# Three of the second prompts' short filters on TensorE instead of VectorE

**Profile.** The page is one execution under the profiler, slowest core; times in us unless marked ns, Lnnn a source line. Parts: engine busy times, 40 slices in busy tenths (PEclk is TensorE's granted clock), DMA queues, the critical chain, the costliest instruction groups (busy, mean ns, idle before and its releaser), DMA issues.

```text
span 999.0 us, 15583 instructions; the slowest of 8 cores (993.5 to 999.0 us)
## 1 busy us (share of the span) xinstructions
PE 923.1 (92%) x5074; PEld 449.0 (45%) x5074; DVE 530.3 (53%) x1105; ACT 395.9 (40%) x696; POOL 85.5 (9%) x107
## 2 busy tenths in 40 slices
PE   4659998999789789999997999999999999999996
PEld 1224454354334336554553444444444444444485
DVE  5882756888786686445684655532122222222234
ACT  3774667441660343554537444332113111131112
POOL 5723100000010101000000200200000000000000
PEclk9868999999999989999999999999999999999999
DMA  9991671290097634972230897699410002100023
GB/s 168 228 156 57 143 181 41 53 193 1 2 126 106 84 45 70 143 101 69 75 128 11 155 206 146 139 171 167 72 53 11 32 27 69 43 11 33 32 69 111
DMA packets 76071, 93.10 MB, mean 93 GB/s; under 512 B 3192, under 2 KB 54072, under 8 KB 75738
## 3 DMA queue, kind: packets, MB, share of 16 engines
q0 software_dynamic: 47952, 45.88, 32.8%
q1 hardware_dynamic: 28042, 46.23, 15.1%
HBM read 123.29 MB, written 14.68 MB: 138 GB/s over the span
## 4 chain that ended last, share of the span: by engine, by line
PE 77%; DVE 11%; ACT 5%; issue 4%; DMA 2%; DVEq 0%; ACTq 0%; SPq 0%; POOLq 0%
PE ps L851 23%; PE ps L862 8%; PE ps L805 7%; PE ps L543 6%; PE ps L686 5%; PE ps L871 4%; PE ps L832 4%; PE ps L679 3%; PE ps L821 3%; PE ps L519 2%; DMA arena<-w_ada 1%; PE ps L618 1%; DVE arena L1360 1%; DVE arena L1235 1%; DVE arena L1390 1%
## 5 line engine op out<-in xcount | busy, mean ns | idle before, releaser
L851 PE MATMUL ps<-arena 128*128 128x512 bf16 x1056 | 228.9, 379 | 0.0
L851 PEld LDWEIGHTS ps<-arena 128*128 128x128 bf16 x1056 | 103.3, 98 | 125.6 <-issue 1.7
L1625 DVE TENSOR_TENSOR arena<-ps,arena 128x512 bf16<-128x512 f32 x66 | 45.7, 692 | 165.0 <-PE ps L851 165.0
L1153 ACT ACTIVATE arena<-ps 128x512 f32<-128x512 f32 x66 | 39.3, 595 | 145.9 <-PE ps L851 145.5
L543 PE MATMUL ps<-arena 128*128 128x512 bf16 x352 | 86.1, 393 | 8.0 <-ACT arena L988 7.8
L805 PE MATMUL ps<-arena 128*128 128x512 bf16 x384 | 89.2, 383 | 0.0
L862 PE MATMUL ps<-arena 128*128 128x512 bf16 x352 | 76.3, 379 | 0.0
L1142 ACT ACTIVATE arena<-arena 128x512 f32<-128x512 f32 x40 | 25.2, 630 | 110.5 <-DVE arena L1601 96.3
L686 PE MATMUL ps<-arena 128*128 128x512 bf16 x288 | 68.8, 389 | 0.0
L1601 DVE SCALAR_TENSOR_TENSOR arena<-ps,sm,arena 128x512 f32<-128x512 f32 x40 | 30.0, 749 | 69.3 <-PE ps L862 57.6
L805 PEld LDWEIGHTS ps<-arena 128*128 128x128 bf16 x384 | 37.6, 99 | 44.5 <-issue 2.8
(11 more groups left out here) (229 smaller groups left out, 1317.6 us busy)
## 6 DMA issues: line engine op xcount, KB each, us to landing
arena<-w_f POOLq DMA_DIRECT2D x10, 1024.0 KB, 34.7
arena<-xT SPq DMA_DIRECT2D x4, 2048.0 KB, 20.9
arena<-w_ada POOLq DMA_DIRECT2D x16, 512.0 KB, 9.4
arena<-w_in POOLq DMA_DIRECT2D x8, 1024.0 KB, 18.0
arena<-xT SPq DMA_DIRECT2D x24, 256.0 KB, 9.3
x1s<-arena SPq DMA_DIRECT2D x24, 256.0 KB, 7.4
arena<-w_ada POOLq DMA_DIRECT2D x4, 1024.0 KB, 38.6
arena<-fts SPq DMA_DIRECT2D x8, 512.0 KB, 4.9
```

What stands on the lines that cost most here:

```text
L851: ins = pe.matmul(ps, lhsT=w[cb][:, k, c:c + 128], rhs=HT[t][:, k, :], start=k == 0, stop=k == 7)
L1153: act.activation(out=SA[ch % 2], in_=B["fa", t, ch], func=AF.Silu).then_inc(A.sem, 1); A("fa", t, ch)
L1625: v.tensor_tensor(out=UT[:, ch, :], in0=B["fb", t, ch], in1=SA[ch % 2], op=ALU.mult).then_inc(V.sem, 1); V("ut", t, ch)
```

**Starting point.**

| what | before |
|---|---|
| median of 3 runs (range) | 1002.03 us (1000.43 to 1003.36) |
| profiled execution: time, span of its slowest core | 1000.54 us, 999.0 us |
| spans of the cores | 993.5 to 999.0 us |
| busy in the span: TensorE / VectorE / ScalarE / GpSimd | 923.1 / 530.3 / 395.9 / 85.5 us |
| in the stretch 250 to 291 us (41 us): TensorE / VectorE / ScalarE | 32.32 / 31.77 / 25.45 us, mean granted clock 0.96 |
| in the stretch 200 to 225 us (25 us): TensorE / VectorE / ScalarE | 24.80 / 21.28 / 11.90 us, mean granted clock 1.00 |
| VectorE filter operations (L1360), both prompt sets | 144, 46.9 us busy, mean 390 ns |
| ScalarE's middle tap (L1002), both prompt sets | 24, 18.6 us busy, mean 777 ns |
| ScalarE's copy of a 128x512 transpose out of PSUM (L1041) | 0.56 to 0.59 us |

**Computes.**

```python
def short_conv3(u, w, b, grid_w):
    ...
    pad = [(0, 0)] * (u.ndim - 2) + [(1, 1), (0, 0)]
    up = jnp.pad(u, pad)
    n = u.shape[-2]
    y = up[..., 0:n, :] * w[0] + up[..., 1:n + 1, :] * w[1] + up[..., 2:n + 2, :] * w[2] + b
    return y.reshape(B, L, C)
...
    u = short_conv3(hu, conv_w, conv_b, grid_w).astype(f32)
    hv, hx1, hx2 = jnp.split(u, 3, axis=-1)
    ...
    z = hx1 * long_conv(hv, kers[0], hb[0])
    z = hx2 * long_conv(z, kers[1], hb[1])
```

**Change tried.** Chunks 2, 5 and 8 of `c1` are filtered by TensorE: ScalarE copies the projection to a bfloat16 buffer `UBC`, seven matmuls with diagonal matrices (one of 512 columns, four of 254, two of 2) add up the taps in a PSUM bank, and ScalarE writes it out with scale and bias. The other 21 prompt filters stay on VectorE; the two `CT` buffers alternate over those 21, and ScalarE's wait for a buffer counts them alone.

```diff
+ON_PE = [("c1", ch) for ch in (2, 5, 8)]
+ON_DVE = [(t, ch) for t in ("c0", "c1") for ch in range(12) if (t, ch) not in ON_PE]
+CT_BEFORE = {x: ON_DVE[i - 2] for i, x in enumerate(ON_DVE) if i >= 2}
...
-    CT = [fl(102400, 512), fl(103424, 512)]
+    CT = [fl(102400, 512), fl(103424, 512)]; UBC = bf(104448, 512)
...
-            if GROUP[t] == 0:
+            if (t, ch) in ON_DVE:
                 return
-            u = UB[t, ch % 2]
+            u = UB[t, ch % 2] if GROUP[t] else UBC
...
+                u4 = u.rearrange("p (s b t) -> p s b t", s=2, b=2); p4 = py.rearrange("p (s b t) -> p s b t", s=2, b=2)
+                pe.matmul(p4[:, :, 0, 1:128], lhsT=tap[0], rhs=u4[:, :, 0, 0:127], start=False, stop=False)
+                pe.matmul(p4[:, :, 1, 0:127], lhsT=tap[0], rhs=u4[:, :, 1, 1:128], start=False, stop=False)
+                pe.matmul(p4[:, :, 1, 127:128], lhsT=tap[0], rhs=u4[:, :, 0, 127:128], start=False, stop=False)
+                pe.matmul(p4[:, :, 0, 0:127], lhsT=tap[2], rhs=u4[:, :, 0, 1:128], start=False, stop=False)
+                pe.matmul(p4[:, :, 1, 1:128], lhsT=tap[2], rhs=u4[:, :, 1, 0:127], start=False, stop=False)
+                ins = pe.matmul(p4[:, :, 0, 127:128], lhsT=tap[2], rhs=u4[:, :, 1, 127:128], start=False, stop=True)
+            ins.then_inc(P.sem, 1); P("cv", t, ch)
...
-            pe.wait_ge(V.sem, V["cv", t, ch])
+            pe.wait_ge(A.sem, A["cv", t, ch]) if (t, ch) in ON_PE else pe.wait_ge(V.sem, V["cv", t, ch])
...
+            if (t, ch) in ON_PE:
+                i = ON_PE.index((t, ch))
+                if i:
+                    act.wait_ge(P.sem, P["cv", *ON_PE[i - 1]])
+                act.copy(out=UBC, in_=B["hu", t, ch]).then_inc(A.sem, 1); A("u", t, ch)
+                B.emptied("act", "hu", t, ch)
+                return
             if t != "own":
 
-                if (t, ch) not in (("c0", 0), ("c0", 1)):
-                    act.wait_ge(V.sem, V["cv", t, ch - 2] if ch >= 2 else V["cv", "c0", 10 + ch])
+                if (t, ch) in CT_BEFORE:
+                    act.wait_ge(V.sem, V["cv", *CT_BEFORE[t, ch]])
...
-                    act.wait_ge(P.sem, P["trm", ch - 2])
+                    act.wait_ge(P.sem, P["trm", ch - 2] if GROUP[t] else P["trc", t, ch - 2])
```

More of the change, by code:

```diff
@@ L556, in cv @@
             pe.matmul(py, lhsT=tap[1], rhs=u, start=True, stop=False)
[L557 to L560, removed]
+            if GROUP[t]:
+                u3 = u.rearrange("p (s t) -> p s t", s=8); p3 = py.rearrange("p (s t) -> p s t", s=8)
+                previous, following = (tap[0], tap[2]) if t == "own" else (tap[2], tap[0])
+                pe.matmul(p3[:, :, 1:64], lhsT=previous, rhs=u3[:, :, 0:63], start=False, stop=False)
+                ins = pe.matmul(p3[:, :, 0:63], lhsT=following, rhs=u3[:, :, 1:64], start=False, stop=True)
+            else:
+                u4 = u.rearrange("p (s b t) -> p s b t", s=2, b=2); p4 = py.rearrange("p (s b t) -> p s b t", s=2, b=2)
[6 more added lines that the diff above has]
+            ins.then_inc(P.sem, 1); P("cv", t, ch)
         def folded(ps, own, oth, ch, sign):
@@ L1001, in hu @@
                 bias = cbt[:, ch:ch + 1] if ch < 4 else CSC[:, row, 4 + ch % 4:5 + ch % 4]
-                act.activation(out=CT[ch % 2], in_=B["hu", t, ch], func=AF.Identity, bias=bias, scale=TAPC[:, ch, 1:2]).then_inc(A.sem, 1); A("u", t, ch)
+                act.activation(out=CT[ON_DVE.index((t, ch)) % 2], in_=B["hu", t, ch], func=AF.Identity, bias=bias, scale=TAPC[:, ch, 1:2]).then_inc(A.sem, 1); A("u", t, ch)
                 return
@@ L1024, in cv @@
             else:
-                row = 2 + (ch >= 8)
+                row = 2 * GROUP[t] + (ch >= 8)
                 scale, bias = CSC[:, row, ch % 4:ch % 4 + 1], CSC[:, row, 4 + ch % 4:5 + ch % 4]
@@ L1345, in cv @@
         def cv(t, ch):
-            if GROUP[t]:
+            if (t, ch) not in ON_DVE:
                 return
             u = B["hu", t, ch].rearrange("p (s b t) -> p s b t", s=2, b=2)
-            c = CT[ch % 2].rearrange("p (s b t) -> p s b t", s=2, b=2)
+            c = CT[ON_DVE.index((t, ch)) % 2].rearrange("p (s b t) -> p s b t", s=2, b=2)
             if ch < 8:
@@ L1832, in sync_program @@
         sp.dma_start(out=RC, in_=rc_d.rearrange("p (a b) -> p a b", a=6)).then_inc(L_rc.sem, 16); L_rc("all")
-        sp.wait_ge(V.sem, V["cv", "c1", 11])
+        sp.wait_ge(V.sem, V["cv", *ON_DVE[-1]])
         sp.wait_ge(P.sem, P["trc", "c1", 7])
```

**Forecast.** VectorE was taken to pace the second prompts' filter stage: 5.6 us of filters and a little lockstep saved, about a microsecond given back. Sum 1002.0 - 5 = 997.0 us, range 994.0 to 1000.8 us.

**Effect.** About level: a run takes 0.36% less time than it did.

The changed kernel takes 998.38 us (median of 6 runs, 997.57 to 999.25); the kernel before, beside it, takes 1001.95 us (6 runs, 1000.43 to 1003.6). The ratio is 0.9964, 95% interval 0.9952 to 0.9976: 3.6 us less. In some executions of any of these kernels one die or both show a lower granted clock and the time is some per cent longer; ratios and averages here leave these out. The profiled execution took 997.94 us, its slowest core's span is 996.4 us.

A forecast was written before the change was run, and what follows sets the result against it.

The forecast's parts named there:

- 5.6 us of filters: Second prompts' short-filter stage: three filters, 1.88 us each, leave VectorE, 5.6 us less work there.
- about a microsecond of new work: Same stage: new ScalarE work and handoffs, expected to give back about a microsecond of the saving.
- an engine that sets the pace: Second prompts' short-filter stage, 246.62 to 285.57 us: VectorE was said to set the pace while TensorE waits for it.
- this lockstep: ScalarE's first filter step waits for the filter two before it, tables stand behind, VectorE waits for them; 15.1 us in all.
- a little: The unquantified part of the lockstep that the prediction expected to save in the stage, besides 5.6 us of filters.
- the products begin at 280 us: End of the filter stage: VectorE should reach the frequency products near 280 us rather than 285.57 us.
- TensorE's price: Seven added matmuls per moved filter in the stage: about 0.75 us a filter, 2.3 us in all.
- its idle time: TensorE's idle time in the stage, put at about 10 us, into which the added matmuls were to fit.
- ScalarE's new work: Three more evictions of 0.6 us, less 0.2 us per copy replacing the 0.78 us step: 1.2 us.
- the gain is kept behind the stage: Products, inverse transform and projections behind 312.54 us move too; TensorE, busy from there on, keeps the gain.

**Why the prediction was right in time and wrong in its reason.**

**The time.** 997.0 us was predicted, 998.38 us was measured; faster, as forecast, by 3.6 us where 5 were expected. That the sum came so near is in part luck: 5.6 us of filters, less about a microsecond of new work, stood where the waits belonged.

**The main cause.** The gain came from ScalarE waiting less for VectorE: put back on top of the filters, these waits cost 4.26 us of the second prompts' filter stage (from VectorE's first filter operation there to its first product) on one core of the profiled execution. The prediction took the gain for VectorE's: three filters of 1.88 us less on an engine that sets the pace. That step failed. On that core, with the three filters put back on VectorE beside the matmuls, VectorE was as busy in the stage as before (28.54 against 28.73 us), and yet the stage took 35.09 us against 34.81 us with the change and 38.95 us without it, and the whole kernel kept a ratio of 0.9970. With ScalarE's waits put back too, the stage was 39.34 to 39.35 us on every core and the ratio 0.9996. The core's granted clock was 1.00 from 248 to 270 us in both kernels; on the five cores where it was 0.92 in both, these waits cost 2.6 to 2.9 us. So, on that core and in this order of putting back, the 4.14 us are: -4.26 us from ScalarE waiting less for VectorE, -0.28 us from VectorE's filters, +0.4 us for the added matmuls and evictions. In another order the shares may differ: the filters taken off VectorE with all of ScalarE's waits kept was not run, and on five other cores the last term has the other sign. The prediction named this lockstep and had its row, 15.1 us over both prompt sets, of which 13.6 us lie in this stage; it put "a little" to its account.

**How the waits cost time.** ScalarE works in program order: a step that waits for VectorE to free one of two buffers also holds up the decay table and the transposes' copies behind it, and VectorE then waits for that table. ScalarE before the change, the step of chunk 3 and the two exponentials behind it:

```profile
254.41 0.78 ACT L1002 ACTIVATE arena<-ps,sm 128x512 f32<-128x512 f32 x1 [2.51 <-DVE arena L1360]
255.09 0.39 ACT L1067 ACTIVATE arena<-arena,sm 128x128 f32<-128x128 f32 x1
255.38 0.39 ACT L1068 ACTIVATE arena<-arena,sm 128x128 f32<-128x128 f32 x1
```

and after it:

```profile
252.82 0.78 ACT L1023 ACTIVATE arena<-ps,sm 128x512 f32<-128x512 f32 x1
253.54 0.40 ACT L1088 ACTIVATE arena<-arena,sm 128x128 f32<-128x128 f32 x1
253.85 0.39 ACT L1089 ACTIVATE arena<-arena,sm 128x128 f32<-128x128 f32 x1
```

Counted from VectorE's first filter (246.62 and 247.89 us) the table's last exponential starts at 8.76 us before and at 5.96 us after. In all, VectorE's filters held ScalarE up for 13.6 us of the stage before (13.0 to 14.6 us on the eight cores) and for 3.1 us after (on every core).

A third buffer for ScalarE's step, with every filter still on VectorE, brought the stage to 35.51 us at best and the kernel to a ratio of 0.9976: most of the gain without any work moved. The Trainium skill's page "Perfetto Trace Analysis" (Optimization Strategy) says that a gap that repeats on an engine can mean too few buffers for the next tile; by that rule the seven waits of up to 3.0 us on ScalarE point to the buffer, and the run with the third buffer agrees. The page looks for the gap on the engine that should be saturated; here it stood on ScalarE, which was busy 23.51 of 38.95 us.

One run does not fit as well: with the changed kernel's steps of chunks 3, 6 and 9 alone made to wait for the later filter again, the stage grew to 35.53 us only and the average core was still 2.1 us faster than that of the kernel before, but the kernel's ratio was 0.9993. Why its slowest core lost the gain is not known.

**Which filters paid.** With chunk 5 alone on TensorE nothing changed (39.01 us of stage at best, ratio 1.0006); with chunks 2 and 8 alone it was as good as with all three (34.97 us, 0.9969). Before the change ScalarE waited 0.72 us for VectorE at the two steps behind chunk 5, 4.83 us at the two behind chunk 2 and 3.87 us at the two behind chunk 8. The prediction's sum, which counts VectorE's time, makes each filter worth the same.

**Why not 5 us.** The forecast let the products begin at 280 us, 33.4 us after the first filter; it was 34.81 us. VectorE's lighter load turned in part into waiting: 10.8 us for tables instead of 9.4 us. What was right: TensorE's price, 0.7 us a filter in place of 0.75 us; that it fits into its idle time, which was 8.45 us of the stage and not about 10; ScalarE's new work, 1.06 us in the stage in place of 1.2 us; and that the gain is kept behind the stage, where the projections start 2.9 us earlier in an execution that had entered the stage 1.27 us later.

**What to carry to other kernels.**

When one engine feeds another through two buffers, and its program order holds other work behind the feeding step, look first at that step's waits: a third buffer, or a few steps that bypass the buffers, may give what moving the work seems to give. To tell load from wait, put the load back alone and read the stage; if the gain stays, the load was not its cause. When only some of several equal pieces are to be moved, take those around which the feeder waits longest.

**What was not expected of the hardware.**

TensorE's clock mattered more once ScalarE's waits were gone. In the stretch 248 to 270 us the granted clock before the change was 0.84 or 0.92 of full speed on all eight cores; after it, 1.00 on five, whose stage took 34.81 or 34.82 us, and 0.92 on three, where it took 36.26 to 36.50 us. TensorE, core 5, before and after, the projection behind the longest wait of the stage (3.2 us before, 2.3 us after, both for VectorE's filter ahead of a transpose):

```profile
255.27 3.17 PE L543 MATMUL ps<-arena 128*128 128x512 bf16 x8
```

```profile
255.92 1.89 PE L547 MATMUL ps<-arena 128*128 128x512 bf16 x8
```

The same eight matmuls take 3.17 us, most of them at the lower level, 1.2 GHz (granted clock 0.50 from 255.27 to 257.50 us), and 1.89 us at 2.4 GHz. The wait does not decide it alone. Cores 1 and 2 of the changed kernel both waited 2.31 us at this place; the eight matmuls behind it:

```profile
254.05 1.89 PE L547 MATMUL ps<-arena 128*128 128x512 bf16 x8
```

```profile
254.31 3.49 PE L547 MATMUL ps<-arena 128*128 128x512 bf16 x8
```

Their stages took 34.81 and 36.49 us. What made the clock fall on the one and not on the other, no run shows.

With the filters and ScalarE's waits both put back, the stage was 39.34 to 39.35 us on the six cores with a granted clock of 0.92 in that stretch and on the two with 1.00 alike; one of these two, at 1.00 in both runs, took 35.09 us with the filters alone put back. So the clock was not the cause of the gain. In the changed kernel the cores at 0.92 took 1.45 to 1.69 us longer than those at 1.00. Before the change the place of the slow matmuls went with 1.1 us: the stage took 38.92 to 38.97 us on the three cores where they came behind the longest wait alone, and 40.01 to 40.06 us on the five where they came behind the next wait, or behind both.
